# The prompt's layer-two projection moved from the experts of tile 4 to those of tile 3

### What is the reference?

```python
def _layer(x, cond, st, ...):
    u = _ln(x) * (1 + sc1) + sh1
    mix, new_st = _mixer(u, st, w_in, ...)          # u @ w_in, three kinds of scans, heads @ w_out
    x = _ln(DEEPNORM_ALPHA * x + g1 * mix) * ln1_w + ln1_b
    u = _ln(x) * (1 + sc2) + sh2
    x = _ln(DEEPNORM_ALPHA * x + g2 * _peer(u, peer_wq, peer_keys, peer_u, peer_v)) * ln2_w + ln2_b
    return x, new_st

def _peer(u, wq, keys, pu, pv):
    ...                                             # product keys: idx and g, 128 experts per token
    def block(args):
        xb, ib, gb = args
        act = jax.nn.gelu(jnp.einsum('thkd,td->thk', jnp.take(pu, ib, axis=0), xb), approximate=False) * gb
        return jnp.einsum('thk,thkd->td', act, jnp.take(pv, ib, axis=0))
```

### Which lines change?

The boundary between the ticks of tile 3 and tile 4 moves from the end of the latents' layer-one mixing to the end of group 2's projection. Tile 3 so has the mixing and then the projection beside its pairs 7 to 57, tile 4 the scan and the mixing of group 2. `work_beside` is altered so that beside the projection in tile 3 VectorE sums the values, as it did in tile 4. `apart`, the ring and the gathers are as before.

```diff
     plan = ((0, b + 1, TICK["mx", 1, "smd"], 0, 60),
             (1, TICK["mx", 1, "smd"] + 1, TICK["mx", 2, "smd"], 7, 58),
             (2, TICK["mx", 2, "smd"] + 1, TICK["mx", 3, "smd"], 7, 58),
-            (3, TICK["mx", 3, "smd"] + 1, TICK["mx", 1, "met"], 7, 58),
-            (4, TICK["mx", 1, "met"] + 1, TICK["mx", 2, "met"], 7, 58),
+            (3, TICK["mx", 3, "smd"] + 1, TICK["ip", 2, "met"], 7, 58),
+            (4, TICK["ip", 2, "met"] + 1, TICK["mx", 2, "met"], 7, 58),
             (5, TICK["mx", 2, "met"] + 1, TICK["mx", 6, "smd"], 7, 60),
...
-    beside, now, heavy = {}, "", True
+    beside, now, it = {}, "", 0
     for ev in ORDER:
         if ev[0] == "m":
             (stage, _, name), _ = TICKS[ev[1]]
             if stage == "mx":
-                now = "products" if name in PRODUCTS and not heavy else ""
+                now = "products" if name in PRODUCTS and it not in (0, 4, 5) else ""
             else:
-                now = stage if heavy else ""
+                now = stage if it in (0, 3, 4, 5) and name != "met" else ""
         elif ev[0] == "e" and ev[1] < DEPTH * TILES:
-            heavy = ev[1] in (0, 4, 5)
-            beside[ev[1] * PAIRS + ev[2]] = now
+            it = ev[1]
+            beside[it * PAIRS + ev[2]] = now
     return beside
```

### Where does the old version spend its time?

How to read it: one execution, slowest core, us unless ns; L and a number is a source line. 1 busy time by engine, 2 the same in 40 slices (tenths; PEclk the granted TensorE clock), 3 DMA queues, 4 the chain that set the end, 5 groups by cost and what they waited for, 6 DMA issues and landing times.

```text
span 4485.2 us, 39146 instructions
## 1 busy us (share of the span) xinstructions
PE 3358.3 (75%) x11012; PEld 1776.8 (40%) x11012; DVE 3219.7 (72%) x7113; ACT 1077.0 (24%) x2687; POOL 2133.5 (48%) x1816
## 2 busy tenths in 40 slices
PE   6688786777777777765686697856777777777776
PEld 4345564424333323324442366633343333333222
DVE  2368687768868868967767477958688687688555
ACT  2102443122122122123312134511222222222211
POOL 0107665454444444466657465635444444445433
PEclk8899778888988998988698898878899899989999
DMA  8979768799999999999899796677999999999998
GB/s 307 367 272 404 285 231 301 288 357 396 406 420 399 411 421 398 409 403 399 313 354 348 276 375 225 233 286 249 413 394 412 416 400 410 416 395 414 422 421 346
DMA packets 355545, 1613.66 MB, mean 360 GB/s; under 512 B 48720, under 2 KB 94160, under 8 KB 226048
## 3 DMA queue, kind: packets, MB, share of 16 engines
q0 software_dynamic: 241920, 1342.28, 75.4%
q1 hardware_dynamic: 109152, 266.68, 16.0%
q10 hardware_dynamic: 4256, 2.20, 0.2%
HBM read 1571.72 MB, written 39.30 MB: 359 GB/s over the span
## 4 chain that ended last, share of the span: by engine, by line
DVE 32%; DMA 27%; PE 26%; issue 8%; POOL 3%; ACT 2%; SPq 1%; DVEq 0%; ACTq 0%; POOLq 0%
DMA big<-in_experts,big 20%; DVE big L1626 10%; PE bank L2319 10%; PE bank L2293 3%; DVE big L1612 3%; PE bank L2064 3%; PE bank L2264 2%; POOL big L2454 2%; DMA big<-in_peer_u,big 2%; PE bank L2059 1%; DVE big L1527 1%; DVE big L1525 1%; DMA big<-in_w_in 1%; DVE big L1524 1%; DVE big L1526 1%
## 5 line engine op out<-in xcount | busy, mean ns | idle before, releaser
L2319 PE MATMUL bank<-big 128*128 128x512 f32 x4056 | 2063.4, 657 | 684.7 <-ACT big L1925 639.6
L1626 DVE CUSTOM_DVE_ANT_0 big<-big 128x1024 f32<-128x1024 f32 x1280 | 1548.9, 1229 | 492.6 <-DMA big<-in_experts,big 422.5
L2454 POOL DMA_INDIRECT big<-in_experts,big x880 | 1051.2, 1195 | 1258.6 <-PE bank L2319 1106.7
L2319 PEld LDWEIGHTS bank<-big 128*128 128x128 f32 x4056 | 804.8, 208 | 1867.3 <-issue 1000.2
L2460 POOL DMA_INDIRECT big<-in_peer_v,big x400 | 487.6, 1219 | 395.6 <-PE bank L2319 207.1
L2451 POOL DMA_INDIRECT big<-in_peer_u,big x400 | 466.0, 1165 | 377.6 <-issue 287.3
L1925 ACT ACTIVATE big<-big 128x128 f32<-128x128 f32 x1014 | 362.1, 396 | 801.8 <-DVE big L1597 686.3
L1931 ACT ACTIVATE big<-big 128x2 f32<-128x2 f32 x640 | 130.3, 204 | 1490.6 <-DVE big L1626 1460.7
L1612 DVE SCALAR_TENSOR_TENSOR big<-big 128x1024 f32<-128x1024 f32 x257 | 330.1, 1285 | 16.7 <-DMA big<-in_peer_v,big 3.2
L2064 PE MATMUL bank<-big 128*128 128x256 f32 x960 | 221.3, 391 | 25.1 <-DMA big<-in_w_in 17.5
L2059 PE MATMUL bank<-big 128*128 128x128 f32 (+1 forms) x768 | 220.0, 446 | 1.8 <-DVE big L1229 1.3
(11 more groups left out here) (255 smaller groups left out, 3036.2 us busy)
## 6 DMA issues: line engine op xcount, KB each, us to landing
big<-in_w_ada SPq DMA_DIRECT2D x24, 2048.0 KB, 12.7
big<-in_w_in SPq DMA_DIRECT2D x48, 1024.0 KB, 9.1
big<-modd SPq DMA_DIRECT2D x34, 512.0 KB, 21.8
big<-in_w_out SPq DMA_DIRECT2D x16, 1024.0 KB, 15.3
big<-in_peer_wq SPq DMA_DIRECT2D x16, 1024.0 KB, 28.9
big<-in_experts,big POOLq DMA_INDIRECT x880, 10.6
y_d<-big SPq DMA_DIRECT2D x20, 512.0 KB, 7.1
big<-y_d SPq DMA_DIRECT2D x20, 512.0 KB, 11.2
```

What stands on the lines that cost most here:

```text
L1626: v_.tensor_tensor_reduce(ring[:, j, 0:D], ring[:, j, 0:D], EU[it % 2], 1.0, 0.0, ALU.mult, ALU.add, DOT[:, n % 16:n % 16 + 1]).then_inc(e ...
L2319: i = mm(ps[4 + h][:, :], DG[:, q % DIAGS * P:(q % DIAGS + 1) * P], ring[:, n % RING, D + 512 * h:D + 512 * h + 512], start=first, stop=last)
L2454: g_.indirect_dma_start(ring[:, n % RING, :], None, io["experts"], offset(N)).then_inc(e_gat[n % RING], 16)
```

### How long did it take before?

| what | value |
|---|---|
| time, median of 3 runs | 4492.02 us (4489.72 to 4495.4) |
| the profiled execution | 4486.99 us, span 4485.2 us |
| busy share of the span | PE 75%, DVE 72%, POOL 48%, PEld 40%, ACT 24% |
| moved | 1613.66 MB, mean 360 GB/s |
| gathers' queue | 241920 packets, 1342.28 MB, 75.4% of the 16 engines' span |
| chain that ended last | DVE 32%, DMA 27%, PE 26%, issue 8% |

### Did it help?

Run time went up by 0.57%.

The changed kernel takes 4522.94 us (median of 7 runs, 4513.67 to 4526.61), the kernel before 4492.02 us beside it (7 runs, 4489.72 to 4503.94). The medians are 31 us apart; the ratio taken over all the runs is 1.0057, with a 95% interval of 1.0042 to 1.0071, so some 26 us slower. The profiled execution took 4522.94 us, its span 4521.1 us (before: 4486.99 and 4485.2).

A forecast was written before the change was run, and what follows sets the result against it. Expert stream bound by transfers where the change acts, except tile 4's scan and mixing, paced by other engines' chains. Tile 3 at 383 plus tile 4 at 412 make 795 instead of 815 us, 20 less: 4472 us, between 4437 and 4510.

The forecast's parts named there:

- took tile 3 as bound by transfers: Tile 3, 337 us before the change: DMA share 1.00 and 409 GB/s, so bound by transfers.
- charged the projection the weights' bytes at 409 GB/s: Tile 3: the moved projection's 12.6 MB of weights add at least 31 us at 409 GB/s, giving 368 us.
- stall the ring of slots: Projection in tile 3: close-standing pair steps and whole-slot release stall the ring, some 15 us more.
- The term for tile 3: Tile 3 with the projection: 368 us at best, 383 us with some 15 us of ring stall.
- Tile 4 was to fall from 478 to 412 us: Tile 4 without the projection: 386 us at tile 3's rate, some 412 with scan and mixing partly bound by their chains.
- The forecast's case for slower: Tile 3's squeezed mixing and tight-order projection cost 60 us, tile 4 returns only 45: about 4507 us; chance of slower 0.25.

### Why was the prediction wrong?

The forecast was 20 us faster, 4472 us, in a range that ended at 4510; the change made the kernel some 26 us slower, 4522.94 us.

The main cause, shown by doing that part alone: to make room for the projection, the mixing that stood beside pairs 7 to 57 of tile 3 (of the 64 pairs of expert slots that each tile gathers) was pressed into pairs 7 to 38. With that alone, and the projection left beside tile 4, the kernel took 4526.29 us against 4489.22 (ratio 1.0077, 1.0053 to 1.0101): as much as the slowdown of the whole change (1.0057, 1.0042 to 1.0071). Tile 3 grew by 33 us there.

Point by point, where lost time is what a stretch took beyond its bytes at 409 GB/s, tile 3's rate before:

- The forecast took tile 3 as bound by transfers and so charged the projection the weights' bytes at 409 GB/s. The rate was true of tile 3 with its mixing spread over 51 pairs; it was a balance, not a property of the tile. This is the step that failed: the sum charged the moved weights at that rate and left the squeeze of the mixing unpriced. In the changed kernel the squeezed mixing ran at 284 GB/s for 80 us and at 350 for 82 us, and 36 us of transfer time were lost (the DMA shares there, 0.78 and 0.92, put 24 us of it down to idle DMA engines). A window of the mixing would have warned: in the kernel before, VectorE was busy 219 of the 264 us from 1700 to 1964 us, and the same mixing was to fit beside three fifths of the pairs.
- It expected the projection to stall the ring of slots by 15 us, because the steps of a pair stand close together in tile 3 and a slot is freed as a whole. Not so: the projection ran 127 us in tile 3 at 402 GB/s and lost 2 us, with 4 more at its start. With the steps of tile 3's pairs set further apart and each slot gathered and freed in two halves, the time was 4523.08 us, and nothing came back against the changed kernel's 4522.94. With the value sums beside the projection on TensorE instead of VectorE the time was 4523.34 us; only in the trace of that kernel does a stall of about the forecast size stand, 13 us lost from the projection to the end of the tile instead of 4.
- The term for tile 3 came out so at 420 us instead of 383: 40 us of bytes (31 were counted, for the weights alone) and 43 of lost time (15 were counted, in the wrong stage).
- Tile 4 was to fall from 478 to 412 us. It fell to 425.5. The direction was right: the bytes left, and scan and mixing were better filled. But of the 61 us of transfer time lost in tile 4 only 15 came back, since the scan still ran at 309 GB/s and the mixing at 378; what held them there stays open. An estimate from these terms: without the 36 us lost in the squeezed mixing the change would have won some 8 us, not 20.
- The forecast's case for slower named the squeezed mixing, but only together with a projection at the tight order, at a cost of 60 us for both in tile 3, and with 45 us back in tile 4: 4507 us. Measured were 81.5 us and 53 back, with 36 of the 43 us of lost time in the mixing.

Which half of the mixing costs more: with only the output products, normalizations and queries squeezed the kernel was 20 us slower (ratio 1.0046, 1.0027 to 1.0066); with only the top-16 searches squeezed the ratio was 1.0016 (0.9996 to 1.0035), not to be told from none, though the trace shows a dip to 329 GB/s for 70 us. How the first half costs is read from the trace of the changed kernel and not shown by a run of its own: no engine is full over the whole half (TensorE 63 and VectorE 59 of 80 us), but TensorE and VectorE are full in turn (TensorE 20.3 of 20.4 us, then VectorE 27.2 of 28.6, then TensorE 19.0 of 19.8), because the output products, the normalization and the queries wait for each other. Every engine takes the steps of the mixing and of the pairs in one order, so the sums that free a slot wait too: GpSimd got freed slots for a pair every 7 to 9 us, where the pair's 2.1 MB need 5.1. In the second half VectorE itself is full (78.8 of 82 us).

That giving the mixing more room returns time is shown in the trace alone: with 39 pairs instead of 32 the two halves ran at 338 and 396 GB/s, and tile 3 took 402.9 us instead of 420.1. By the times, 4509.34 us at a ratio of 1.0052 (1.0028 to 1.0075), it isn't settled.

Three more things stay open. The two halves squeezed alone cost 15 and 9 us of tile 3, both together 33. Their dips add up, 21 and 14 us lost against 38, and the loose stretch beside each ran above 409 GB/s (421 for 180 us, 414 for 160) and made up some 5 and 2 us; the rest is not explained. The squeeze also hands six of the value sums beside the mixing from VectorE to TensorE, which no run held apart. And the projection in tile 3 with the mixing at its full 51 pairs was not run, for the tile has only 64 pairs.

The Trainium skill, "Perfetto Trace Analysis", section "Optimization Strategy", says that where the most-contended engine changes over time, interleaving those regimes may help. The trace agrees only in part: scan and mixing of tile 4, the stages with idle transfers, won 15 us, but the regime that the work was moved into was already two regimes in balance, and lost 43.

### What carries over to other kernels?

A stretch at full transfer rate may be in balance with the work beside it: before more work is put there, count for that stretch the bounding engine's work per unit of the stream (here per pair: 5.1 us of transfer, against 2.3 us of dots, 1.3 for a value sum and over 3 of the mixing's normalization on VectorE in the squeezed stretch) and not only the bytes that come in. Where a move compresses something else to make room, price the compression by itself, and test it by itself: it is one line, and here it cost as much as the whole change. A stretch in which no engine is full on average can still be full engine by engine in turn: cut the windows at the steps of its chain. To find lost time, divide each stage's bytes by the rate that the same stream held where transfers bound it (here 409 GB/s), and compare stage by stage.

### What did the runs show of the hardware that was not expected?

Whole slots of 8 KB rows came at 420 to 423 GB/s with a DMA share of 1.01 to 1.02 (420 in the lead-in of tile 3 before, 421 for 180 us in the kernel with the first half squeezed, 423 from 2000 to 2020 us in the changed kernel); the same rows fetched as two halves of 4 KB came at 408 to 413 GB/s with the share at 1.03 (tile 3 of the kernel with its pairs set apart, 1680 to 1720 and 1920 to 1980 us). That is some 2 to 3% less. Over the projection and the end of tile 3 as a whole no such loss shows: 403 GB/s split (1890 to 2048 us), 398 whole (1893 to 2046 us). The Trainium skill, "Perfetto Trace Analysis", section "Roofline", puts the ceiling of a single active core at about 435 GB/s, set by its 16 DMA engines. The trace agrees: the highest of the 20 us stretches read here, 423 GB/s, stays just under it.

Weight loads and gathers together did not exceed this: beside the projection they moved 402 GB/s at a share of 1.00. The Trainium skill, "DMA: Bandwidth & Descriptors", section "Issuing engines are not separate DMA queues", says that transfers started by different engines run on the same 16 DMA engines. The trace agrees, with SyncE's weight loads and GpSimd's gathers at 402 GB/s together.
